# Time-mix group norm: logarithm and exponential on ScalarE in place of a root there and a reciprocal on VectorE

### What does this kernel compute?

```python
    mean = jnp.mean(y, axis=-1, keepdims=True)
    var = jnp.mean(jnp.square(y - mean), axis=-1, keepdims=True)
    y = ((y - mean) * lax.rsqrt(var + GN_EPS)).reshape(B, S, C)
    y = y * ln_w.astype(jnp.float32) + ln_b.astype(jnp.float32)
    bonus = jnp.sum(r_h * k_h * r_k.astype(jnp.float32), axis=-1, keepdims=True) * v_h
    y = (y + bonus.reshape(B, S, C)).astype(h.dtype)
    return (y * g) @ w_o
```

### Which lines change?

The root with its bias becomes a logarithm with the same bias, written back to the same PSUM bank, and an exponential with scale -0.5 that writes the reciprocal root to SBUF; the exponential waits for the logarithm on a semaphore. The reciprocal on VectorE goes. The root called ahead of its use becomes a logarithm and an exponential called ahead. Two semaphores are counted anew: the wait for `b1_abs` becomes a second count of `b1_pad`, and the last `try_root` waits for 5.

```diff
@@ fast_scalar
-        try_root(c, act, 2 if AFTER[name] == "l0_mix" else 4)
+        try_root(c, act, 2 if AFTER[name] == "l0_mix" else 5)
@@ b1_scalar
-    act.wait_ge(S["b1_abs"], 1)
+    act.wait_ge(S["b1_pad"], 2)
@@ b1_vector
-    v.tensor_tensor(s[:, 0:8], s[:, 16:24], c.p("lru_lambda", 0, 8), ALU.max).then_inc(S["b1_abs"], 1)
+    v.tensor_tensor(s[:, 0:8], s[:, 16:24], c.p("lru_lambda", 0, 8), ALU.max).then_inc(S["b1_pad"], 1)
@@ rw_scalar
-    try_root(c, act, 3)
+    act.wait_ge(S["std_tried"], 2)
+    A(c.std[:, 1:2], c.eps[:, 0:1], ACT.Ln).then_inc(S["std_tried"], 1)
+    act.wait_ge(S["std_tried"], 3)
+    A(c.std[:, 1:2], c.std[:, 1:2], ACT.Exp, scale=-0.5).then_inc(S["std_tried"], 1)
@@ rw_scalar, head_root
-        A(W[2][:, 2 * g:2 * g + 2, :], c.ps[:, 4 + g, :].rearrange("p (m t) -> p m t", m=2), ACT.Sqrt,
-          bias=c.eps[:, 2:3]).then_inc(S["rw_gn_std"], 1)
+        A(c.ps[:, 4 + g, :], c.ps[:, 4 + g, :], ACT.Ln, bias=c.eps[:, 2:3]).then_inc(S["rw_gn_log"], 1)
+        act.wait_ge(S["rw_gn_log"], g + 1)
+        A(W[2][:, 2 * g:2 * g + 2, :], c.ps[:, 4 + g, :].rearrange("p (m t) -> p m t", m=2), ACT.Exp,
+          scale=-0.5).then_inc(S["rw_gn_std"], 1)
@@ rw_vector
-            ch.step(v.reciprocal(W[2][sl], W[2][sl]))
             ch.step(v.tensor_tensor(W[5][sl], W[5][sl], W[2][sl], ALU.mult))
             v.tensor_tensor(W[7][sl], W[5][sl], V.bonus[sl], ALU.add).then_inc(S["rw_out"], 1)
```

### What did one profiled run look like?

One profiled execution on the slowest core, in us unless ns is written; L12 is line 12 of the kernel. 1 busy time (PEld: TensorE's weight loads), 2 busy tenths in 40 slices (PEclk: granted clock), 3 DMA queues, 4 the chain that ended last, 5 costly groups with the idle time before them and its releaser, 6 DMA issues.

```text
span 2057.1 us, 39354 instructions
## 1 busy us (share of the span) xinstructions
PE 2021.5 (98%) x16934; PEld 1901.4 (92%) x16934; DVE 1124.1 (55%) x1958; ACT 375.2 (18%) x777; POOL 1014.4 (49%) x775
## 2 busy tenths in 40 slices
PE   8999999999999999999989999999999999999998
PEld 7888887899998999978788999999999999999998
DVE  3635144356515675345757577726773455576752
ACT  1343012134301000024421210001000231120000
POOL 0000000258862788400001568885888677547884
PEclk9999999999999999999999999999999999999999
DMA  8634443344443444523102344444444544434441
GB/s 323 172 132 144 153 164 115 125 163 171 177 165 123 166 175 172 190 103 104 42 4 103 105 163 166 171 175 154 176 165 164 205 158 150 148 119 165 173 175 63
DMA packets 43879, 307.63 MB, mean 150 GB/s; under 512 B 5289, under 2 KB 5545, under 8 KB 7745
## 3 DMA queue, kind: packets, MB, share of 16 engines
q1 hardware_dynamic: 40752, 291.78, 39.8%
q0 software_dynamic: 2096, 7.31, 1.4%
q10 hardware_dynamic: 864, 6.10, 0.7%
HBM read 302.54 MB, written 2.62 MB: 148 GB/s over the span
## 4 chain that ended last, share of the span: by engine, by line
PE 91%; DVE 6%; issue 1%; ACT 1%; DMA 0%; DVEq 0%; SPq 0%
PE ps L587 57%; PE ps L252 15%; PE ps L311 5%; PE ps L249 3%; PE ps L271 1%; PE ps L286 1%; DVE sb_work L425 1%; PE ps L1658 1%; DVE sb_xn L2595 1%; DVE sb_work L418 1%; PE ps L1683 1%; PE ps L393 0%; DVE sb_h L788 0%; DMA sb_ring<-stream 0%; PE ps L2160 0%
## 5 line engine op out<-in xcount | busy, mean ns | idle before, releaser
L587 PE MATMUL ps<-sb_work,sb_ring 128*128 128x128 f32 x3968 | 476.2, 275 | 0.3 <-DVE sb_work L1977 0.3
L587 PEld LDWEIGHTS ps<-sb_work,sb_ring 128*128 128x128 f32 x3968 | 459.4, 192 | 1.0 <-issue 0.5
L555 POOL TENSOR_TENSOR sb_table<-sb_ring 128x512 f32<-128x512 f32 x126 | 161.2, 1279 | 368.9 <-PE ps L587 190.2
L587 PE MATMUL ps<-sb_work,sb_table 128*128 128x128 f32 x2256 | 285.4, 275 | 0.0
L587 PEld LDWEIGHTS ps<-sb_work,sb_table 128*128 128x128 f32 x2256 | 268.4, 192 | 0.0
L558 POOL TENSOR_TENSOR sb_ring<-sb_ring 128x512 f32<-128x512 f32 x189 | 260.4, 1378 | 0.0
L557 POOL TENSOR_TENSOR sb_table<-sb_table,sb_ring 128x512 f32<-128x512 f32 x126 | 176.1, 1398 | 9.9
L587 PE MATMUL ps<-sb_xn,sb_ring 128*128 128x128 f32 x1440 | 175.5, 275 | 0.0
L587 PEld LDWEIGHTS ps<-sb_xn,sb_ring 128*128 128x128 f32 x1440 | 168.6, 192 | 0.4
L560 POOL TENSOR_TENSOR sb_table<-sb_ring,sb_table 128x512 f32<-128x512 f32 x126 | 168.2, 1335 | 0.0
L252 PE MATMUL ps<-sb_work,sb_ring 128*128 128x256 f32 x736 | 162.8, 380 | 0.0
(11 more groups left out here) (442 smaller groups left out, 2912.6 us busy)
## 6 DMA issues: line engine op xcount, KB each, us to landing
sb_ring<-stream SPq DMA_DIRECT2D x275, 1024.0 KB, 4.8
sb_table<-decay ACTq DMA_DIRECT2D x1, 1536.0 KB, 21.1
bias_rows<-sb_relg POOLq DMA_DIRECT2D x1, 1536.0 KB, 34.6
sb_con<-consts ACTq DMA_DIRECT2D x1, 1216.0 KB, 9.3
sb_table<-lora POOLq DMA_DIRECT2D x1, 1152.0 KB, 6.3
sb_h<-x SPq DMA_DIRECT2D x2, 512.0 KB, 6.1
sb_ring<-stream SPq DMA_DIRECT2D x2, 512.0 KB, 8.2
sb_work<-gates ACTq DMA_DIRECT2D x1, 1024.0 KB, 13.9
```

Of the source, the lines that this page charges most:

```text
L555: v.tensor_tensor(s[:, 0], a[1][0], a[1][1], ALU.add).then_inc(S["fw_ready"], 1)
L587: ins = mm(fast_bank(c, g, b)[:, i * P:i * P + P], *(sides[::-1] if token_major else sides), start=first and i == 0 and j == 0, stop=last ...
```

### How fast was the old version?

| What | Value |
|---|---|
| Runs | 2057.79, 2061.82, 2063.45 us; median 2061.82 |
| Profiled execution | 2058.87 us, its span 2057.1 us |
| TensorE matmul busy | 2021.5 us, 98% of the span |
| VectorE, ScalarE, GpSimd busy | 1124.1, 375.2, 1014.4 us |
| TensorE on the chain that ended last | 91% |
| VectorE on that chain | 6% |
| ScalarE on that chain | 1% |
| Mean granted TensorE clock | 0.995 |

### Did it help?

New time over old: 1.0061, so slower.

The changed kernel took 2072.24 us (median of 5 runs, 2069.53 to 2073.19), the kernel before 2061.14 us (median of 5, 2057.79 to 2063.45). The ratio is 1.0061, 95% interval 1.005 to 1.0071: the change costs some 12.6 us by the ratio, 11.1 us by the medians. The profiled execution took 2073.14 us, its span 2071.3 us, mean granted clock 0.991 (before 0.995). VectorE's busy time fell from 1124.1 to 1107.7 us, ScalarE's rose from 375.2 to 390.8 us.

What follows compares the result with a forecast made beforehand. TensorE was taken to set the end, with the fourth exponential becoming its gate. The later start less the saved 0.8 us wait gave plus 11 us, with some clock plus 12: 2074 us, range 2059 to 2078.

Steps and rivals of the forecast that it cites:

- Eight loads, a group of 3.9 us: ScalarE's four logarithm-exponential groups: each function gets its own 1.28 us load, 3.9 us a group, ending near 1101.4.
- TensorE's start 11.8 us later, its wait of 0.8 us saved: Output projection: TensorE starts at 1101.6 instead of 1089.8, without its 0.8 us wait for VectorE; plus 11 us.
- The clock, put at about 1 us: TensorE at the output projection: so long a wait may also cost some clock, raising plus 11 us to plus 12.
- The root of the next norm needs a load again, which hides: Root at L356 on ScalarE: needs a new table load, which fits into the 4.43 us idle before it.
- VectorE's saving does not reach the end: VectorE loses five reciprocals, 3.35 us for a whole group; groups fall to about 2.1 us and no longer delay TensorE.
- The rival, one table for both, +0.5 us: One table serves logarithm and exponential: TensorE starts 1.3 us later, saves 0.8; time 2062.3 us; chance 0.38.

### Why was the prediction right?

The prediction was 2074 us, slower; the kernel took 2072.24 us, 1.0061 times the time before (1.005 to 1.0071). The main cause is that each of the four logarithms and each of the four exponentials is preceded by a table load of 1283 ns on ScalarE, in a place where TensorE has no other work of the program and waits: its matmuls of the output projection started 11.40 us later. With one table that serves both functions loaded ahead, and every pass kept, the ratio was 1.0008 (0.9998 to 1.0017).

**Eight loads, a group of 3.9 us: right.** A group took 3.88 us. The ground for it was a tanh and a sigmoid in the trace of before that got a load each although only copies and squares lay between them; the logarithm and the exponential were treated alike. This was an inference from one pair of functions, and the step on which the forecast hung; one table for both was given a chance of 0.38. That the loads are enough by themselves was shown in the kernel before: with an exponential of a 128x1 tile ahead of each root, which put eight loads between the roots, it took 1.0044 times as long (1.0028 to 1.0061).

**TensorE's start 11.8 us later, its wait of 0.8 us saved: right.** From the end of ScalarE's third square, the last pass ahead of the first logarithm, to the first matmul of the projection it was 4.70 us before and 16.10 us after, 11.40 us more; the predicted 16.5 us (from 1085.1 to 1101.6) was 0.4 us too long. The matmuls wait for all four results because they overwrite the four banks that ScalarE reads. The second wait, 0.79 us for VectorE between the first and the second unit of the projection, is gone.

**The clock, put at about 1 us: the right mechanism, too small.** The granted clock was 0.50 during the wait of 9.58 us and for more than 4.5 us after it, and the projection's first unit took 9.83 us in place of 7.14, 2.7 us more. With matmuls that nothing reads filling the wait, the projection started as late but its first unit took 7.17 us at clock 1.00, and the stretch from the third square to the projection's end was 2.66 us shorter. The sum comes out as 11.40 - 0.79 + 2.69 - 0.27 (the later units, 20.72 us in place of 20.99) = 13.03 us, against the 13.05 us by which the stretch grew. The predicted sum of 12 us is this close in part by luck: a start put 0.4 us too late and a clock put 1.7 us too cheap err in opposite directions.

**The root of the next norm needs a load again, which hides: right.** In the changed kernel the load ran at 1135.14, right after the last square, and the root started when its mean came, 4.92 us after that load's end.

**VectorE's saving does not reach the end: right.** The five reciprocals took 1.75 + 1.74 + 3 x 3.35 = 13.5 us. Two pieces of that lay on TensorE's path: the wait of 0.79 us between its first and its second unit, and some 0.95 us of the wait ahead of the first, since the fourth root had ended at 1088.80 and TensorE started only at 1089.79, when VectorE's first block had come. The first piece was saved; the second was taken back by ScalarE's added passes. Even with no load between the passes the projection ended 0.34 us sooner than before and no more: the fourth exponential is then the gate, and TensorE starts 5.38 us after the third square.

**The rival, one table for both, +0.5 us: it did not happen here, and its mechanism is right.** When the kernel loaded the joint table ahead by its name, in place of the two calls ahead of use, TensorE's start moved by 0.68 us (1.3 was forecast), and the time by between -0.02% and +0.17%. The Trainium skill, "ScalarE: Activation LUTs", section "Table sets: the hidden batching unit", lists a set that holds both exp and ln and counts one load for the two. The trace agrees that such a set serves both, with no load row between eight passes, but only where the kernel names it; left to itself the compiled program loaded eight times.

### What carries over to other kernels?

Before an operation is moved to ScalarE, count the table loads that will stand between its passes and look for whom they make wait: two functions that alternate can cost more than the work that they save, and the loads do not stand in the kernel's text; here the trace showed them. Name a table that serves both, or put all passes of one function first: eight loads between the passes, one and none gave ratios of 1.0061, 1.0012 and 1.0008. A saving on an engine that is not the gate (here 13.5 us of VectorE) is worth only the waits that it ends and that no other engine takes over (here 0.79 us), and a new wait of TensorE can cost more than its length: here 11.40 us of later start brought 2.69 us of slower matmuls.

### What did the runs show of the hardware?

The clock's price was higher after a longer wait. After an idle stretch of TensorE of 2.40 us (one table for both functions, loaded ahead) the first unit of the projection took 7.17 us and the clock was 1.00 throughout. After 4.13 us (all logarithms first, one load) it took 8.66 us, with a mean granted clock of 0.64 over its first half. After 9.21 us (the kernel before with eight loads put between its roots) it took 9.09 us, and after 9.58 us (the change) 9.83 us. But the length of one wait is not all: in the changed kernel the clock was at 0.50 already after an earlier idle stretch of 2.34 us, about as long as the 2.40 us that left it at 1.00. What made the difference between these two, the runs do not show.

A switch of tables costs little more than its load here: the load began 0.02 us after the pass ahead had ended, and the next pass 0.01 us after the load. A logarithm and an exponential took 1.18 us together without loads and 3.88 us with two, so a switch cost 1.35 us, 1.28 of it the load. The Trainium skill, "ScalarE: Activation LUTs", section "What ACT_TABLE_LOAD costs", adds a drain of about 1380 ns to the 1283 ns of a load. By that a group would take, as an estimate, 3.88 + 2 x 1.38 = 6.6 us; the trace shows 3.88 us, and the measurement decides.
